# Order of ScalarE between attention and dense work, and memory weights fetched as whole rows

## The edit

ScalarE's order: while the dense work done in the model is more than 12 us past what the next score step asks for, ScalarE takes attention's operation where both are ready.

Memory's weights: a chunk of wk, wq or wv was a block of 128 columns of all 1024 rows; now it is 128 whole rows. wk's and wv's products are therefore summed over the eight chunks into banks 4 to 7, all at once, and evicted by four copies of 512 columns where there were eight of 256. All other fills of this stretch use banks 0 to 3. The transposed wq lies in one block of 16 KB, and the first two loads of attention's k, v and q come later. The copy of a projection's fill stands right behind the first unit of memory that follows it.

```diff
--- before.py
+++ after.py
@@ -124,6 +124,7 @@
         self.slot = {}
         self.spent = {}
         self.holder = {}
+        self.sums_after = []
 
     def banks(self, units, ring):
         n = 0
@@ -354,11 +355,17 @@
     fills = [("mk", n) for n in range(8)] + [("mq", n) for n in range(8)] + [("mf", kc, hp) for kc in range(8) for hp in range(2)]
     fills += [("mv", n) for n in range(8)] + [("mo", h, mb, half) for half in range(2) for h in range(4) for mb in range(2)]
     for key in fills:
-        units = [("fill",) + key, (key[0] + "e",) + key[1:]]
+        units = [("fill",) + key]
+        if key[0] not in ("mk", "mv"):
+            units.append((key[0] + "e",) + key[1:])
+        elif key[1] == 7:
+            units += [(key[0] + "e", j) for j in range(4)]
         if key[0] != "mf" and last_fill(chunk_of(key)) == key:
             c = chunk_of(key)
             units += [("mwl", c + 8)] if c + 8 < 32 else []
         out.append(units)
+        if key == ("mv", 1):
+            out.append([("kv", 0), ("kv", 1)])
     return out
 
 
@@ -441,9 +448,10 @@
             sets = []
             P.banks(first, [0, 1, 2, 3, 4, 5])
             done = len(first)
-            first += [("memld",), ("mwl", 0), ("mwl", 1), ("kv", 0), ("kv", 1), ("memn",)] + [("mwl", c) for c in range(2, 8)]
+            P.sums_after = [P.holder.get(b) for b in (4, 5)]
+            first += [("memld",), ("mwl", 0), ("mwl", 1), ("memn",)] + [("mwl", c) for c in range(2, 8)]
         first.append(("fill", "ip", t, n))
-        if F:
+        if F and ("ie", (F - 1) // 16, (F - 1) % 16) not in first[-40:]:
             first.append(("ie", (F - 1) // 16, (F - 1) % 16))
         if F % 4 == 0 and F:
             first.append(("st", (F - 4) // 16, (F - 4) % 16 // 4))
@@ -487,12 +495,18 @@
         if F % 12 == 8 and F < 70:
             first.append(("cast", casts.pop(0), ("pe_f", "ip", t, n)))
         if F > MEM_FROM + 1:
+            group = 0
             while mem and (n_mem - len(mem)) * (16 * NT - 2 - MEM_FROM) <= n_mem * (F - MEM_FROM - 1):
                 first += mem.pop(0)
-    first += [("ie", NT - 1, 15), ("st", NT - 1, 3)]
+                if group == 0:
+                    first.append(("ie", t, n))
+                group += 1
+    if ("ie", NT - 1, 15) not in first[-40:]:
+        first.append(("ie", NT - 1, 15))
+    first.append(("st", NT - 1, 3))
     for m in mem:
         first += m
-    P.banks(first[done:], [0, 1, 2, 3, 4, 5, 6, 7])
+    P.banks([u for u in first[done:] if u[1:2] not in (("mk",), ("mv",))], [0, 1, 2, 3])
 
     line, tail = branch_line()
     second = [("meet", "in"), ("kv", 2), ("kv", 3)] + merge(line, range(0, SPLIT[0]))
@@ -646,6 +660,7 @@
 AHEAD = 3
 LEAD = 10
 BUS = 280.0
+BEHIND = 12.0
 SHARE = {"ga": 1.0, "out": 1.0, "up": 1.0, "dn": 1.0}
 
 
@@ -694,10 +709,12 @@
     table, bus = None, 0.0
     busy, tiled = {}, False
     dense = 0.0
+    score = min(u[1] for u in queue["pe"][1] if u[0] == "qk")
     pace = pacing(queue["pe"][0])
     out = {e: list(head) for e in queue}
     for _ in range(sum(len(q) for e in queue for q in queue[e])):
         best = None
+        late = score < len(STEPS) and dense - pace[score] > BEHIND
         for e in queue:
             heads = []
             for n, q in enumerate(queue[e]):
@@ -713,7 +730,7 @@
                 continue
             soon = min(h[0] for h in heads)
             heads = [h for h in heads if h[0] <= soon]
-            h = max(heads, key=lambda z: z[1]) if e in ("pe", "dve") else min(heads, key=lambda z: z[1])
+            h = max(heads, key=lambda z: z[1]) if e in ("pe", "dve") or e == "act" and late else min(heads, key=lambda z: z[1])
             if best is None or h[0] < best[0]:
                 best = (h[0], e, h[1], h[2])
         assert best is not None
@@ -723,6 +740,8 @@
         us = time_of(e, u)
         if e == "pe" and n == 0:
             dense += us
+        if u[0] == "qk":
+            score = u[1] + 1
         if e == "pe":
             t += 0.1 if u[0] == "qk" or tiled == "qk" else 0.0
             tiled = u[0]
@@ -949,7 +968,7 @@
     th = [[carve(work, 36 * KB + 2 * KB * i, [128, TT], F32) for i in range(2)]] * (NT - 1) + [[Aw[:, i, :] for i in range(2)]]
 
     mst = [r3([128, 512], BF16) for _ in range(2)] + [carve(att_mem, 30 * KB + KB * i, [128, 512], BF16) for i in range(2)]
-    wqT = [carve(att_mem, KB * o_, [128, D], BF16) for o_ in (2, 4, 6, 10, 12, 14, 18, 20)]
+    wqT = carve(att_mem, 0, [128, 8, D], BF16)
     memx = carve(att_mem, 42 * KB, [128, 2, D], F32)
     mwb = [carve(att_mem, o_ * KB, [128, 1024], BF16) for o_ in (22, 50, 34, 36, 38, 40, 42, 44)]
     xnm = carve(att_mem, 26 * KB, [128, 2, D], BF16)
@@ -1030,7 +1049,7 @@
         rows = {"mk": wk_d, "mv": wv_d, "mq": wq_d, "mo": wo_d}[k].rearrange("(kc p) n -> p kc n", p=128)
         if k == "mo":
             return rows[:, 2 * a[0]:2 * a[0] + 2, 512 * a[1]:512 * a[1] + 512], 2
-        return rows[:, :, 128 * a[0]:128 * a[0] + 128], 8
+        return rows[:, a[0]:a[0] + 1, :], 1
 
     def chunk_view(c):
         k = 2 if MEM_CHUNKS[c][0] == "mo" else 8
@@ -1164,6 +1183,12 @@
             if k == "dn" and a[3]:
                 for w in need("pe", landed(("dn", a[0], a[1], a[3])), ("pool_am", a[0], 15 if a[3] == 1 else 21)):
                     pe.wait_ge(*w)
+            elif k in ("mk", "mv"):
+                o = g = None
+                if a[0] == 0:
+                    before = [z for held in P.sums_after for z in freed(held)] + [("act_set", "H3"), ("dve_set", "g3")]
+                    for w in need("pe", *(before if k == "mk" else [("act_mem", "mk", 3)])):
+                        pe.wait_ge(*w)
             else:
                 base = key[:4] if k == "dn" else key
                 for w in need("pe", *(freed(prior[base]) or (behind_attention(base) if prior[base] is None else []))):
@@ -1249,8 +1274,9 @@
                 for w in need("pe", ("act_mem", "mt", 7), ("mw%d" % (c % 8), c)):
                     pe.wait_ge(*w)
                 wv = chunk_view(c)
-                for kc in range(8):
-                    mm = pe.matmul(o[:, 0:NMEM], lhsT=wv[:, kc, :], rhs=memhT[:, kc, :], start=(kc == 0), stop=(kc == 7))
+                for m in range(8):
+                    mm = pe.matmul(ps[4 + m // 2][:, 256 * (m % 2):256 * (m % 2) + 256], lhsT=wv[:, m, :], rhs=memhT[:, n, :],
+                                   start=(n == 0 and m % 2 == 0), stop=(n == 7), skip_group_check=True)
                 mm.then_inc(*done)
             elif k == "mq":
                 c = chunk_of(key)
@@ -1260,17 +1286,17 @@
                 transposes(o.bitcast(BF16), lambda i: wv[:, i, :], ident_bf[:]).then_inc(*done)
             elif k == "mf":
                 kc, hp = a
-                for w in need("pe", ("act_mem", "mq", 7), ("act_mem", "mk", 7)):
+                for w in need("pe", ("act_mem", "mq", 7), ("act_mem", "mk", 3)):
                     pe.wait_ge(*w)
                 for hh in range(2):
                     for c2 in range(2):
                         ch = 2 * (2 * hp + hh) + c2
-                        mm = pe.matmul(o[:, 256 * hh:256 * hh + 256], lhsT=wqT[ch][:, kc * 128:(kc + 1) * 128], rhs=memKT[:, ch, :], start=(c2 == 0), stop=(c2 == 1))
+                        mm = pe.matmul(o[:, 256 * hh:256 * hh + 256], lhsT=wqT[:, ch, kc * 128:(kc + 1) * 128], rhs=memKT[:, ch, :], start=(c2 == 0), stop=(c2 == 1))
                 mm.then_inc(*done)
             elif k == "mo":
                 h, mb, half = a
                 c = chunk_of(key)
-                for w in need("pe", ("act_mem", "mv", 7), ("mw%d" % (c % 8), c)):
+                for w in need("pe", ("act_mem", "mv", 3), ("mw%d" % (c % 8), c)):
                     pe.wait_ge(*w)
                 wv = chunk_view(c)
                 for c2 in range(2):
@@ -1633,16 +1659,16 @@
                     act.wait_ge(*w)
                 act.activation(out=memhT[:, kc, :], in_=bank("mt", kc).bitcast(BF16)[:, 0:256], func=AF.Copy, scale=gcols[:, 3, kc:kc + 1]).then_inc(*up("act_mem", "mt", kc))
             elif k in ("mke", "mve"):
-                n = a[0]
-                for w in need("act", ("pe_f", k[:2], n)):
+                j = a[0]
+                for w in need("act", ("pe_f", k[:2], 7)):
                     act.wait_ge(*w)
                 dst = memKT if k == "mke" else memVT
-                act.activation(out=dst[:, n, :], in_=bank(k[:2], n)[:, 0:NMEM], func=AF.Copy).then_inc(*up("act_mem", k[:2], n))
+                act.activation(out=dst[:, 2 * j:2 * j + 2, :], in_=ps[4 + j].rearrange("p (n m) -> p n m", n=2), func=AF.Copy).then_inc(*up("act_mem", k[:2], j))
             elif k == "mqe":
                 n = a[0]
                 for w in need("act", ("pe_f", "mq", n), ("pe_f", "mt", 7)):
                     act.wait_ge(*w)
-                act.activation(out=wqT[n], in_=bank("mq", n).bitcast(BF16), func=AF.Copy).then_inc(*up("act_mem", "mq", n))
```

(3 more changed lines are left out.)

## What the kernel has to compute

```python
h = rms_norm(x, norm_mix_pre)
q, k, v, u, gate_logits = split(h @ w_in)                # w_in: 1024 x 4096
# stick-breaking attention, 8 heads x 64, strictly causal
z = q @ k.T * 64 ** -0.5
log_fail = where(causal, log_sigmoid(-z), 0.0)
log_remain = reverse_cumsum(log_fail) - log_fail
o_attn = where(causal, exp(log_sigmoid(z) + log_remain), 0.0) @ v
o_ssm = s5_branch(u, ...)
x = x + rms_norm((gate_attn * (o_attn @ w_branch_attn) + gate_ssm * (o_ssm @ w_branch_ssm)) @ w_out)
# 4-head cross-attention into 256 memory tokens
h = rms_norm(x, norm_xa_pre); m = rms_norm(mem, norm_mem)
k = m @ wk; v = m @ wv                                   # wq, wk, wv, wo: 1024 x 1024
x = x + rms_norm(softmax((h @ wq) @ k.T / 16) @ v @ wo)
# gated MLP, width 2816, with a causal convolution of width 3
x = x + rms_norm((gelu(gate) * val) @ w_down)
```

## The kernel as it stood

| what | before |
|---|---|
| time, median of 3 | 3235.64 us (3235.51 to 3501.57) |
| the profiled execution | 3240.42 us; span of its slowest core 3238.8 us |
| spans of the 8 cores | 3221.2 to 3238.8 us |
| granted clock, mean of each core | 0.972 to 0.976 |
| TensorE (PE) busy | 2952.1 us, 91% |
| ScalarE (ACT) busy | 2497.9 us, 77% |
| VectorE (DVE) busy | 2116.7 us, 65% |
| GpSimd (POOL) busy | 438.6 us, 14% |
| PE busy in 900 to 2900 us | 1921.70 of 2000 us |

### One profiled run, no edit

How to read it: one execution, slowest core, us unless ns; L and a number is a source line. 1 busy time by engine, 2 the same in 40 slices (tenths; PEclk the granted TensorE clock), 3 DMA queues, 4 the chain that set the end, 5 groups by cost and what they waited for, 6 DMA issues and landing times.

```text
span 3238.8 us, 55526 instructions; the slowest of 8 cores (3221.2 to 3238.8 us)
## 1 busy us (share of the span) xinstructions
PE 2952.1 (91%) x16971; PEld 1326.3 (41%) x16971; DVE 2116.7 (65%) x3841; ACT 2497.9 (77%) x3161; POOL 438.6 (14%) x612
## 2 busy tenths in 40 slices
PE   4998777799899999999999999999999999999789
PEld 2445455334343434343444433333434343433344
DVE  3772189467855785578657864777478846783476
ACT  5565478788778887888888888888888888888452
POOL 1002100011210021012101120112011200121012
PEclk9999989899999999999999999999999999999899
DMA  8778986585945343534363435333534263334243
GB/s 230 160 203 141 189 127 144 136 184 129 174 136 180 103 124 109 199 90 115 121 205 102 117 98 187 117 101 101 195 111 127 89 195 123 97 102 153 86 118 111
DMA packets 477815, 447.81 MB, mean 138 GB/s; under 512 B 54824, under 2 KB 448184, under 8 KB 474424
## 3 DMA queue, kind: packets, MB, share of 16 engines
q1 hardware_dynamic: 426480, 409.52, 42.9%
q0 software_dynamic: 50880, 34.71, 8.6%
q10 hardware_dynamic: 168, 0.04, 0.0%
HBM read 424.29 MB, written 80.74 MB: 156 GB/s over the span
## 4 chain that ended last, share of the span: by engine, by line
PE 68%; ACT 11%; issue 8%; DMA 7%; DVE 5%; POOL 1%; SPq 0%; ACTq 0%; DVEq 0%; POOLq 0%
PE pp L1438 7%; PE pp L1339 6%; PE pp L1441 6%; PE pp L1148 5%; PE pp L1348 5%; PE pp L1423 4%; PE pp L1152 4%; PE pp L1157 4%; PE pp L1391 4%; PE pp L1286 3%; PE pp L1138 3%; PE pp L1294 3%; PE pp L1192 2%; ACT att_mem L1596 2%; DMA q_s<-work 2%
## 5 line engine op out<-in xcount | busy, mean ns | idle before, releaser
L1604 ACT ACTIVATE att_mem<-pp 128x1024 bf16<-128x1024 f32 (+2 forms) x576 | 548.7, 953 | 190.5 <-PE pp L1441 184.9
L1589 ACT ACTIVATE att_mem<-pp 128x1024 bf16<-128x1024 f32 (+2 forms) x576 | 548.2, 952 | 183.9 <-PE pp L1391 66.5
L1596 ACT ACTIVATE att_mem<-att_mem 128x1024 bf16<-128x1024 bf16 (+2 forms) x576 | 566.1, 983 | 0.4
L1961 DVE TENSOR_TENSOR att_mem<-att_mem 128x1024 bf16<-128x1024 bf16 (+3 forms) x512 | 333.2, 651 | 328.2 <-ACT att_mem L1596 325.1
L1438 PE MATMUL pp<-att_mem,ntri 128*128 128x512 bf16 (+3 forms) x1152 | 329.5, 368 | 41.6 <-ACT att_mem L1596 39.4
L1339 PE MATMUL pp<-work 128*128 128x512 bf16 x1300 | 335.4, 380 | 19.6 <-DVE work L2130 12.8
L2215 POOL TENSOR_TENSOR work<-work 128x512 bf16<-128x512 f32 x176 | 227.4, 1322 | 798.9 <-ACT work L1709 659.4
L1148 PE MATMUL pp<-work 128*128 128x512 bf16 x1300 | 335.0, 380 | 0.0
L1441 PE MATMUL pp<-att_mem,nones 128*128 128x512 bf16 (+2 forms) x1088 | 308.0, 365 | 0.0
L2124 DVE SCALAR_TENSOR_TENSOR work<-pp,cols,work 128x511 f32<-128x511 f32 x352 | 260.6, 740 | 13.5 <-ACT work L1703 12.9
L1423 PE MATMUL pp<-att_mem 64*128 64x512 bf16 (+3 forms) x1152 | 217.0, 372 | 54.2 <-ACT att_mem L1604 51.4
(11 more groups left out here) (277 smaller groups left out, 4905.2 us busy)
## 6 DMA issues: line engine op xcount, KB each, us to landing
work<-up_bf SPq DMA_DIRECT2D x176, 512.0 KB, 5.4
work<-x SPq DMA_DIRECT2D x64, 512.0 KB, 7.7
work<-w_in_bf SPq DMA_DIRECT2D x32, 1024.0 KB, 8.6
work<-down_bf SPq DMA_DIRECT2D x32, 1024.0 KB, 5.4
work<-w_out_bf SPq DMA_DIRECT2D x16, 1024.0 KB, 8.1
work<-xq_bf SPq DMA_DIRECT2D x16, 1024.0 KB, 6.8
work<-xo_bf SPq DMA_DIRECT2D x16, 1024.0 KB, 6.2
out<-work SPq DMA_DIRECT2D x32, 512.0 KB, 3.7
```

The costliest lines, as they stand in the source:

```text
L1589: act.activation(out=ew_sb[n % 4][:, :, c0:TT], in_=pz[:, :, c0:TT], func=AF.Exp).then_inc(*up("act_e", n))
L1596: act.activation(out=sp_sb[n % 2][:, :, c0:TT], in_=ew_sb[n % 4][:, :, c0:TT], func=AF.Ln, bias=1.0).then_inc(*up("act_sp", n))
L1604: act.activation(out=ew_sb[n % 4][:, :, c0:TT], in_=pz[:, :, c0:TT], func=AF.Exp).then_inc(*up("act_w", n))
L1961: dve.tensor_tensor(out=rn[:, :, c1:TT], in0=ro[:, :, c1:TT], in1=s_[:, :, c1:TT], op=ALU.add).then_inc(*up("dve_R", n))
```

## On the chip

The kernel now needs 0.77% less time.

The kernel after takes 0.9923 of the time before, with a 95% interval of 0.9901 to 0.9944: about 3211 us against 3235.6 us, 25 us less. The profiled execution took 3210.33 us. (Two of the four executions after, 3258.09 and 3356.14 us, had one die at a lower clock; the ratio leaves such executions out.)

The account below looks back on a forecast made before the run. TensorE was taken to bound both touched stretches; 12 us gained in the first stage and 5 us in the third gave 3235.6 - 12 - 5 = 3219 us, with a range of 3198 to 3241 us.

Parts of the forecast that it names:

- the two terms that made it: First stage, where memory's weights are folded in: 12 us gained; third stage, ScalarE's order: 5 us gained.
- First step: First stage: whole-row chunks land sooner, 9 of 15.9 us idle go; with 4 for the clock, less 1, 12 us.
- Second step: First stage: with TensorE busier its clock stays up; 13.88 us busy at 0.66 become 9.2, 4 us more.
- Third step: Third stage: ScalarE's new order gains 5 of the 54.6 us TensorE loses to attention's ScalarE operations.
- The way to the other side: Delayed dense copies stall TensorE, the first stage's four-bank ring stalls the projection: 20 us lost against 12 gained, 3244 us.

## Afterwards

### Why the prediction was right in its direction and wrong in its steps

**The total.** I forecast 3219 us, 17 us less, in a range of 3198 to 3241; measured were about 3211 us, 25 us less. That the number came near was luck, for neither of the two terms that made it held, and the stretch that gave the gain is in neither.

**The main cause.** The gain comes from the end of attention. Before, ScalarE took dense work first, attention lagged, and its last 8 of 576 steps were left when the seventh tile's dense work was done. Where one ran alone it took 4.2 us, at the lower level of the clock, 1.2 GHz, for part of the time (0.64 granted from 2973 to 3020 us), and TensorE then waited 6.2 us for attention's last result to come back from memory. The new order lets the steps run beside dense work, where a step's eight matmuls take 1.73 us. The stretch behind the eighth tile's opening went from 264.3 to 225.2 us, and the one ahead of it grew by 13.7 us. Of the 39.1 us behind it, 17.9 are idle time of TensorE, 13.8 the matmuls of the eight steps, which only moved, and about 7.4, by estimate, the lower clock. With ScalarE's order alone the kernel took 0.9908 of the time before, with memory's part alone 0.9998.

**First step, 12 us from memory's whole-row chunks: failed, it gave none.** The prediction took the idle 15.9 us at 280 to 340 us as the price of crowded DMA engines. Its premise held: wq's chunks landed in 6.0 us where it had been 16.3, and the DMA share there fell from 1.26 to 1.52 down to 0.87 to 1.04. The packets under 512 bytes, 54,824 on the page before, were 30,248 after, 24,576 fewer, which is 24 chunks of 1024 pieces. So the old chunks, cast to bfloat16, were written in pieces of 256 B, the new ones in rows of 2 KB. The Trainium skill, page "DMA: Bandwidth & Descriptors", section "Specifications", puts the least transfer at line rate at 512 B. The trace agrees as far as these landings go, 16.3 and 6.0 us; no run has a length between. But TensorE's 9.1 us of waits for wq's chunks on core 7 turned into waits for ScalarE, which had to free banks while it waited for the stores of the folded weights: 8.5 us in one line, the longest 7.0. The wait that ended last had hidden another, of nearly equal length. Spreading the loads that sat ahead of those stores moved the stage by 1.1 us only, so what holds it now, the four banks left to the projection or the four buffers from which the folded weights are stored, stays open.

**Second step, the clock, 4 us of those 12: failed.** The clock at 320 to 340 us rose from 0.66 to 0.86, but fell to 0.91 in the windows 280 to 300 and 360 to 380 us; over the stage, 268.5 to 388.3 us, it is 0.93 before and after.

**Third step, 5 of the 54.6 us that TensorE waits for attention's ScalarE operations: wrong place.** These waits did not fall but rose, to 66.7 us. The prediction read waits only up to 2950 us and took ScalarE's order as a matter of who waits in the middle of the kernel. In the windows just behind, 2950 to 3050 us, TensorE was busy 81.56 of 100 us at clocks of 0.86 and 0.80, after 0.99 busy at full clock just ahead; that is where the lag of one stream showed. After, it is busy 90.91 of those 100 us. The Trainium skill, page "TensorE: Matmul & The Clock Gate", Part 1, says that a monitor sets TensorE's clock by how busy it has been; the trace agrees, with 0.64 granted from 2973 to 3020 us before, where TensorE was busy 28.56 of 47 us, and 1.00 in the same stretch after, where it was busy 45.82.

**The way to the other side**, that delayed dense copies on ScalarE stall TensorE, did not happen in this kernel: the two largest of TensorE's waits for dense operations on ScalarE, 620 to 2950 us on core 7, came to 6.8 us before and 4.8 us after. A slower kernel came about with the same rule and attention paced later (LEAD from 10 to -10): the eight steps were left over again, TensorE idled 17.6 us more ahead of the eighth tile, and the kernel took 1.0078 of the time before. Whether the rule or the pacing did that is not shown.

**Why the gain is 25 us.** It is not enough that no step is left over. With ScalarE's new order applied only from step 448 on, the steps of the eighth tile, the end was cured as well (227.2 us), but the catching up, squeezed into a short stretch, cost 22.6 us and not 13.7, and the kernel took 0.9955 of the time before. With the old order and attention allowed 30 steps ahead no step was left over either, but attention ended only 6.7 us ahead of the opening of the eighth tile, TensorE waited 15.5 us for the result, and the kernel took 0.9987 of the time before. With the change it ends 20.0 us ahead, and no such wait is left.

### What to carry to other kernels

Where two streams are interleaved by a planned order, count what is left of each when the other ends, and price it alone and in company: here a serial step took 4.2 us alone, and its matmuls 1.73 us beside dense work. Here the rule that kept the lagging stream up all along was better than the one that caught up at the end (0.9908 against 0.9955 of the time before), and the last result needed a margin for its way back. Before a faster transfer is counted as a gain, look for the wait that stands behind the one it removes.

### What the runs showed of the hardware

Eight loads of 128 KB each, every one of 32 x 16 runs of 128 elements, held SyncE's queue for 17.0 us before and for 22.6 us after. The issue of such loads was not an instant, and whatever stood behind them in the queue came that much later.

The time up to the projection's end differed from core to core, 370.7 to 386.7 us in one execution of the same program, and the spans of the cores followed it: 3192.8 us on the first of these cores and 3208.8 us on the other. The kernel's time is set by the slowest, so a difference of a few microseconds must be read from means over cores, and even these ranged from 378.4 to 382.9 us up to the projection's end in five executions of the same first stage.
